# Gate rows gated over the dead decays, byte masks, the gate bias as a weight row, six weight tiles kept on chip, two norm rows spread on chip

**Profiler page.** One profiled execution on the slowest core, in us unless ns is written; L12 is line 12 of the kernel. 1 busy time (PEld: TensorE's weight loads), 2 busy tenths in 40 slices (PEclk: granted clock), 3 DMA queues, 4 the chain that ended last, 5 costly groups with the idle time before them and its releaser, 6 DMA issues.

```text
span 1561.8 us, 15344 instructions
## 1 busy us (share of the span) xinstructions
PE 1354.4 (87%) x4350; PEld 718.7 (46%) x4350; DVE 1063.8 (68%) x2675; ACT 651.1 (42%) x1705; POOL 598.3 (38%) x539
## 2 busy tenths in 40 slices
PE   8999979899777998889887999998988888887776
PEld 7886535445433554334343654444444344433322
DVE  4687677777777657767665566776676665566675
ACT  4664343333334455533333454544343423333332
POOL 0101344444454433344434333334444444444442
PEclk9999999999999999999999999999999999999999
DMA  7896999999999999999999999999999999999996
GB/s 264 288 366 232 421 421 400 422 421 421 422 421 422 421 422 422 423 422 420 422 421 407 421 422 423 422 399 423 413 417 410 422 412 421 422 419 416 414 420 273
DMA packets 99059, 627.44 MB, mean 402 GB/s; under 512 B 11088, under 2 KB 11360, under 8 KB 33440
## 3 DMA queue, kind: packets, MB, share of 16 engines
q0 software_dynamic: 75936, 544.49, 84.5%
q1 hardware_dynamic: 23040, 82.00, 13.4%
HBM read 625.39 MB, written 1.05 MB: 401 GB/s over the span
## 4 chain that ended last, share of the span: by engine, by line
DMA 37%; PE 36%; DVE 17%; issue 5%; ACT 3%; POOL 1%; ACTq 0%; POOLq 0%; DVEq 0%; SPq 0%
DMA row<-in_uv,ids 37%; PE psum L1391 35%; DVE row L1180 7%; ACT gate_diag L736 1%; POOL row L529 1%; ACT diag L746 1%; DVE look L1102 1%; DVE numbers L1107 1%; DMA row<-in_uv,half_ids 1%; DVE topi L1041 1%; PE psum L1452 1%; DVE scores L1033 0%; DVE topi L1030 0%; DVE candpos L1030 0%; DVE candpos L1041 0%
## 5 line engine op out<-in xcount | busy, mean ns | idle before, releaser
L1391 PE MATMUL psum<-row,diag 128*128 128x512 f32 x1978 | 946.5, 620 | 188.9 <-ACT diag L746 184.6
L1180 DVE SCALAR_TENSOR_TENSOR row<-row,hn 128x1024 f32<-128x1024 f32 x512 | 623.8, 1224 | 425.9 <-DMA row<-in_uv,ids 420.7
L529 POOL DMA_INDIRECT row<-in_uv,ids x508 | 578.3, 1138 | 868.6 <-PE psum L1391 760.7
L1391 PEld LDWEIGHTS psum<-row,diag 128*128 128x128 f32 x1978 | 368.1, 196 | 673.4 <-issue 371.3
L726 ACT ACTIVATE acted<-dots 128x2 f32<-128x2 f32 x256 | 52.0, 203 | 783.6 <-DVE row L1180 770.4
L746 ACT ACTIVATE diag<-gate_diag,acted 128x128 f32<-128x128 f32 x495 | 173.9, 386 | 0.1
L736 ACT ACTIVATE gate_diag<-consts,gate 128x128 f32<-128x128 f32 x495 | 168.6, 386 | 1.4 <-DVE gate L1172 0.8
L1391 PE MATMUL psum<-raw,hT_mix 128*128 128x512 f32 x152 | 71.4, 592 | 0.0
L1391 PEld LDWEIGHTS psum<-hT_query,raw 128*128 128x128 f32 x480 | 58.7, 193 | 13.5 <-issue 13.5
L882 DVE TENSOR_TENSOR tile_lo<-raw,tile_hi 128x1024 fp32r<-128x1024 f32 x32 | 39.2, 1224 | 29.9 <-ACT tile_hi L573 29.9
L1391 PE MATMUL psum<-hT_query,raw 128*128 128x128 f32 x480 | 58.9, 276 | 0.0
(11 more groups left out here) (238 smaller groups left out, 1099.5 us busy)
## 6 DMA issues: line engine op xcount, KB each, us to landing
raw<-in_a_in SPq DMA_DIRECT2D x32, 512.0 KB
raw<-in_w_q SPq DMA_DIRECT2D x32, 512.0 KB
raw<-in_b_rv SPq DMA_DIRECT2D x32, 512.0 KB
raw<-in_b_qk SPq DMA_DIRECT2D x16, 512.0 KB
row<-in_uv,ids POOLq DMA_INDIRECT x508
aout<-in_a_out SPq DMA_DIRECT2D x13, 512.0 KB, 7.4
early_q<-in_w_q SPq DMA_DIRECT2D x12, 512.0 KB, 8.4
raw<-in_b_out SPq DMA_DIRECT2D x6, 512.0 KB
```

Of the source, the lines that this page charges most:

```text
L529: pool.indirect_dma_start(rows[s][:, :], None, t[f"uv{l}"][:, :], bass.IndirectOffsetOnAxis(ids[:, h, g, k:k + 1], 0)).then_inc(row_loaded ...
L1180: dve.scalar_tensor_tensor(u, u, 1.0, hn[:, h, :], ALU.mult, ALU.mult, accum_out=dots[:, h, g, k:k + 1]).then_inc(dotted, 1)
L1391: return pe.matmul(o, a, b, start=start, stop=stop, skip_group_check=True)
```

**Old kernel.**

| what | value |
|---|---|
| time, median of 3 | 1560.76 us (1560.62 to 1562.68) |
| the profiled execution: its own time, its span | 1563.54 us, 1561.8 us |
| granted TensorE clock, mean | 0.972 |
| PE (TensorE matmul) busy | 1354.4 us (87%) |
| DVE (VectorE) busy | 1063.8 us (68%) |
| ACT (ScalarE) busy | 651.1 us (42%) |
| POOL (GpSimd) busy | 598.3 us (38%) |
| DMA | 627.44 MB, mean 402 GB/s |
| the chain that ended last | DMA 37%, PE 36%, DVE 17%, issue 5%, ACT 3% |

**Reference program.**

```python
def mixer_b(h, w_in, w_g2, b_g, norm_g, w_out):            # layer 1
    proj = h @ w_in
    q, k, v, r, g_lr = jnp.split(proj, [512, 1024, 2048, 3072], axis=-1)
    log_a = jax.nn.log_sigmoid((g_lr @ w_g2 + b_g).astype(f32)) / 16.0
    ...                                                     # o = causal attention of q, k, v with decays cumsum(log_a)
    o = rmsnorm(o, norm_g).reshape(B, L, 1024)
    o = o * jax.nn.silu(r)
    return o @ w_out

def peer(h, w_q, k1, k2, u_tab, v_tab):                     # after each mixer, per block of 128 tokens
    q = (xb @ w_q).reshape(128, 8, 256)
    ...                                                     # 8 heads: top 16 of 128 x 128 product keys -> eid, gate
    u_e = jnp.take(u_tab, eid, axis=0)
    act = jax.nn.gelu(jnp.einsum('thkd,td->thk', u_e, xb), approximate=False)
    v_e = jnp.take(v_tab, eid, axis=0)
    return jnp.einsum('thk,thkd->td', (gate * act).astype(xb.dtype), v_e)

def reference(x, ...):
    for i in range(2):
        x = x + mixer(rmsnorm(x, norm_mix[i]))
        x = x + peer(rmsnorm(x, norm_ffn[i]), ...)
    return rmsnorm(x, final_norm)
```

**Patch.**

- `KEPT` gains the tiles 2 and 3 of `b_rv` and 5 and 6 of `b_out`, `HELD` the tiles 12 and 13 of `w_q1` (head 6): each of the six is loaded once rather than twice. `b_rv` 2 is loaded ahead of layer 0's output weights, three others once queries 8 to 10 have used the places that they take, and head 6's tiles into the place of `gq`, `gk`, `gcum` and `ed0`, after the last decays of half 1. One semaphore stands for all seven kept tiles.
- The masks are bytes rather than 32-bit words (128 KB rather than 512 KB).
- The gate bias `b_g` is row 32 of `w_g2`, against a row of ones in `g_lrT`; the broadcast bias tile and its addition on VectorE go. `w_g2` now lies in a part of `qT` and is loaded at step 120, after layer 0's last scores.
- The norm rows loaded at steps 48 and 374 come as one row of 4 KB each; TensorE spreads them over the partitions by a product with a row of 1/16, and ScalarE copies them times 16.
- `r` stays in PSUM banks 0 and 1 until step `w` = 61: the copy on ScalarE goes, the sigmoid reads PSUM at `w` = 58 (before 51), and VectorE's gating at `w` = 61 (before 51) reads PSUM, waits for the last level of scores (issued by TensorE at `w` = 60) and writes where the decayed q and k were.
- Head 6's query of half 0 moves from `w` = 62 to 66 of the next block. The choice of a block's first head is spread over the steps 113 to 116. `dots` and `acted` have two sets rather than sixteen. The constants are loaded without the unused part.

```diff
-HELD = [("b_out", 0), ("b_out", 1), ("w_q1", 3)]
-KEPT = [("b_out", 2), ("b_out", 3), ("b_out", 4)]
+HELD = [("b_out", 0), ("b_out", 1), ("w_q1", 3), ("w_q1", 12), ("w_q1", 13)]
+KEPT = [("b_out", 2), ("b_out", 3), ("b_out", 4), ("b_rv", 2), ("b_rv", 3), ("b_out", 5), ("b_out", 6)]
+KEPT_PLACE = (26, 27, 28)
+KEPT_LATE = [i for i in range(len(KEPT)) if i < 3 or i >= len(KEPT) - len(KEPT_PLACE)]
-FIRST_RV, SIGMOID, SILU = 29, 48, 51
+FIRST_RV, SIGMOID, SILU = 29, 58, 61
...
 (sync)
             stage("a_in", AIN, RAW_SLOTS, N_AIN)
+            for i in range(len(KEPT)):
+                if i not in KEPT_LATE:
+                    sp.dma_start(kept[i][:, :], t[KEPT[i][0]][KEPT[i][1]]).then_inc(kept_loaded, 16)
...
+                if m == PLACE["b_rv", N_BRV - 1, 1]:
+                    sp.wait_ge(qk_decayed, 2 * (B_LEVELS + 1))
+                    for i in (3, 4):
+                        sp.dma_start(held[i][:, :], t["w_q1"][HELD[i][1]]).then_inc(held_loaded[HELD_LOADS[i]], 16)
...
 (gpsimd)
-                pool.dma_start(gain_row[:, :], t["gains"][i].partition_broadcast(P)).then_inc(gain_loaded[gain_loads[0]], 16)
+                if gain_loads[0] < len(gain_loaded) - 2:
+                    pool.dma_start(gain_row[:, :], t["gains"][i].partition_broadcast(P)).then_inc(gain_loaded[gain_loads[0]], 16)
+                else:
+                    pool.dma_start(gain_row[0:1, :], t["gains"][i:i + 1]).then_inc(gain_loaded[gain_loads[0]], 16)
...
                 if n == MASKS_AT:
                     pool.wait_ge(query_used, len(QUERIES))
                     pool.dma_start(masks[:, :, :], t["masks"]).then_inc(gla_loaded, 16)
+                    pool.wait_ge(scores_done[0], len(QUERIES) // 2)
+                    pool.dma_start(w_g2, t["w_g2"]).then_inc(gla_loaded, 16)
...
 (scalar)
+            def copy_gain(number, bank):
+                for d in range(2):
+                    act.wait_ge(gain_spread, 2 * number + d + 1)
+                    act.activation(gain_row[:, d * BANK:(d + 1) * BANK], psum[:, bank + d, :], ACT.Copy, scale=16.0).then_inc(gain_copied, 1)
...
                 if w == SIGMOID:
-                    act.wait_ge(br_copied, 2 * h + 2)
-                    act.activation(bo[:, :], br[:, :], ACT.Sigmoid).then_inc(sig_done, 1)
+                    act.wait_ge(weight_used, PLACE["b_rv", KB - 1, h] + 1)
+                    act.wait_ge(level_done, level_number(h, B_LEVELS))
+                    for half in range(2):
+                        act.activation(bo[:, half * BANK:(half + 1) * BANK], psum[:, half, :], ACT.Sigmoid).then_inc(sig_done, 1)
...
 (vector)
                 if w == SILU:
-                    dve.wait_ge(sig_done, h + 1)
+                    dve.wait_ge(sig_done, 2 * h + 2)
+                    dve.wait_ge(level_done, level_number(h, B_LEVELS + 1))
+                    for half in range(2):
+                        cols = slice(half * BANK, (half + 1) * BANK)
+                        dve.tensor_tensor(br[:, cols], psum[:, half, :], bo[:, cols], ALU.mult).then_inc(br_gated, 1)
+                    dve.wait_ge(br_gated, 2 * h + 2)
                     r3 = br[:, :].rearrange("p (g v) -> p g v", g=B_HEADS)
-                    after(did(dve.tensor_tensor(r3, r3, bnorm_row[:, :].unsqueeze(1).broadcast_to([P, B_HEADS, B_HV]), ALU.mult)))
-                    dve.tensor_tensor(br[:, :], br[:, :], bo[:, :], ALU.mult).then_inc(silu_done, 1)
+                    dve.tensor_tensor(r3, r3, bnorm_row[:, :].unsqueeze(1).broadcast_to([P, B_HEADS, B_HV]), ALU.mult).then_inc(silu_done, 1)
...
 (tensor)
+            def spread_gain(number, bank):
+                pe.wait_ge(gain_loaded[len(gain_loaded) - 2 + number], 16)
+                for d in range(2):
+                    product(psum[:, bank + d, :], tri16[0:1, :], gain_row[0:1, d * BANK:(d + 1) * BANK], start=True, stop=True).then_inc(gain_spread, 1)
...
-        "masks": np.stack(masks, axis=1).astype(np.uint32),
+        "masks": np.stack(masks, axis=1).astype(np.uint8),
```

More of the change, by code:

```diff
@@ L33 @@
 U32 = mybir.dt.uint32
+U8 = mybir.dt.uint8
 ALU = mybir.AluOpType
@@ L67 @@
 N_SMALL = 4
-N_GLA = 5
+N_GLA = 4
 EXPERTS = NK * NK
@@ L93 @@
 MASKS_AT = 120
+GAIN_ROWS = {112: (0, 6), 3 * PICKS - 8: (1, 0)}
 RAW_SLOTS = 4
@@ L125 @@
     + [("w_q1", c, 1) for c in (N_WQ - 2, N_WQ - 1, *range(N_WQ - 2))])
-HELD = [("b_out", 0), ("b_out", 1), ("w_q1", 3)]
-KEPT = [("b_out", 2), ("b_out", 3), ("b_out", 4)]
+HELD = [("b_out", 0), ("b_out", 1), ("w_q1", 3), ("w_q1", 12), ("w_q1", 13)]
+HELD_USES = [(3, 0), (12, 0), (13, 0), (3, 1), (12, 1), (13, 1)]
+HELD_LOADS = (0, 0, 1, 2, 2)
+KEPT = [("b_out", 2), ("b_out", 3), ("b_out", 4), ("b_rv", 2), ("b_rv", 3), ("b_out", 5), ("b_out", 6)]
+KEPT_PLACE = (26, 27, 28)
+G_ROWS = 33
+KEPT_LATE = [i for i in range(len(KEPT)) if i < 3 or i >= len(KEPT) - len(KEPT_PLACE)]
 WEIGHTS = [w for w in WEIGHTS if w[:2] not in HELD + KEPT]
@@ L140 @@
     [(0, g, PICKS + 104 + 6 * g) for g in range(2)] + [(0, 2 + i, 2 * PICKS + 3 * i) for i in range(4)]
-    + [(0, 6, 2 * PICKS + 62), (0, 7, 2 * PICKS + 93)]
+    + [(0, 6, 2 * PICKS + 66), (0, 7, 2 * PICKS + 93)]
     + [(1, 7, 2 * PICKS + 104), (1, 0, 2 * PICKS + 110)] + [(1, 1 + i, 3 * PICKS + 3 + 10 * i) for i in range(6)])
@@ L216, in sem @@
             return ctx.enter_context(nc.semaphore(name))
-        consts = sb("consts", [P, 3, P], align=64)
-        ident, iota, tri16 = consts[:, 0, :], consts[:, 1, :], consts[:, 2, :]
+        ident = sb("ident", [P, P], align=64)[:, :]
+        consts = sb("consts", [P, P + TOPK], align=64)
+        tri16, iota = consts[:, 0:P], consts[:, P:P + TOPK]
         keysT = sb("keysT", [P, 2, 2, NK])
@@ L246, in trunk @@
         gate = sb("gate", [P, TT, P_HEADS, TOPK])
-        dots = sb("dots", [P, TT, P_HEADS, TOPK])
-        acted = sb("acted", [P, TT, P_HEADS, TOPK])
+        dots = sb("dots", [P, 2, TOPK])
+        acted = sb("acted", [P, 2, TOPK])
         topv = sb("topv", [P, TT, 2, TOPK])
@@ L282, in trunk @@
         yT_other = [hn[:, 1, :].rearrange("p (a b) -> p a b", a=KB), scores[:, 1, 0:P_HEADS, :]]
-        (_, gq, gk, gcum, ed0, ed1, qe0, qe1, ke0, ke1, k_last, score_in, score_x, bv, br, bo, masks) = overlay([
+        (_, gq, gk, gcum, ed0, ed1, qe0, ke0, qe1, ke1, k_last, score_in, score_x, bv) = overlay([
             ("pad_rows", [P, ROW_SLOTS * 2 * D], F32),
@@ L290, in trunk @@
             ("qe0", [P, B_HEADS, P], F32),
+            ("ke0", [P, B_HEADS, P], F32),
             ("qe1", [P, B_HEADS, P], F32),
-            ("ke0", [P, B_HEADS, P], F32),
             ("ke1", [P, B_HEADS, P], F32),
@@ L297, in trunk @@
             ("bv", [P, TT, D], F32),
+        ])
+        (_, br, bo) = overlay([
+            ("pad_decays", [P, ROW_SLOTS * 2 * D + 5 * B_HEADS * P], F32),
             ("br", [P, D], F32),
             ("bo", [P, D], F32),
-            ("masks", [P, B_LEVELS + 1, P], U32),
         ])
@@ L304, in trunk @@
         early_q = [wide(place, f"early_q{j}", [P, TILE]) for j, place in enumerate(EARLY_PLACE)]
+        held_late = [wide(18, "held_q12", [P, TILE]), wide(19, "held_q13", [P, TILE])]
+        kept_wide = [wide(place, f"kept_wide{place}", [P, TILE]) for place in KEPT_PLACE]
         last_wide = wide(29, "last_wide", [P, TILE])
@@ L307, in trunk @@
         held = [scores[:, 1, 0:P_HEADS, :].rearrange("p a b -> p (a b)"), last_wide, scores[:, 1, P_HEADS:P_ROWS, :].rearrange("p a b -> p (a b)")]
-        kept = [sb(f"kept{i}", [P, TILE]) for i in range(len(KEPT))]
-        aout += kept
-        bg_row = sb("bg_row", [P, B_KEY])
+        held += held_late
+        kept = [sb(f"kept{i}", [P, TILE]) for i in range(len(KEPT) - len(KEPT_PLACE))]
+        aout += kept[:N_AOUT - len(AOUT_PLACE)]
+        kept += [kept_late for kept_late in kept_wide]
+        masks = sb("masks", [P, B_LEVELS + 1, P], U8)
         bnorm_row = sb("bnorm_row", [P, B_HV])
-        w_g2 = sb("w_g2", [B_RANK, B_KEY])
+        w_g2 = qT[0:G_ROWS, :, P:T]
         w_g = sb("w_g", [P, KB, B_RANK])
-        g_lrT = sb("g_lrT", [B_RANK, P])
+        g_lrT = sb("g_lrT", [G_ROWS, P])
         gain_cols = sb("gain_cols", [P, 2, KB])
@@ L338, in trunk @@
         other_used = sem("other_used")
+        gain_spread, gain_copied = sem("gain_spread"), sem("gain_copied")
         gain_applied, rstd_ready, first_ids_ready = sem("gain_applied"), sem("rstd_ready"), sem("first_ids_ready")
@@ L364, in trunk @@
         yT_other_ready = sem("yT_other_ready")
-        early_loaded, held_loaded, held_used = sem("early_loaded"), [sem(f"held_loaded{i}") for i in range(len(HELD))], sem("held_used")
-        kept_loaded = [sem(f"kept_loaded{i}") for i in range(len(KEPT))]
+        early_loaded, held_loaded, held_used = sem("early_loaded"), [sem(f"held_loaded{i}") for i in range(3)], sem("held_used")
+        kept_loaded = sem("kept_loaded")
         gates_ready, gate_spread, ids_ready, shifted, exps = (
@@ L376, in trunk @@
```

(115 more changed lines are left out.)

**After the run.** The kernel now needs 0.72% less time.

The changed kernel takes 1550.44 us, the median of 4 runs (1549.76 to 1550.62), against 1560.76 us. The two medians lie 10.3 us apart. The ratio on record is not their quotient (0.9934): it is 0.9928, with a 95% interval of 0.9916 to 0.9939, which puts the gain at 11.2 us of 1560.76, between 9.5 and 13.1. Forecast were 1549 us and a range of 1545.5 to 1554.

What follows compares the result with a forecast made beforehand. The prediction took the DMA engines to bound the kernel from about 160 to 1500 us. Its byte terms summed to 12.0 us less than 1560.8, about 1549 us, between 1545.5 and 1554 us 8 times in 10.

Steps and rivals of the forecast that it cites:

- Six tiles loaded once rather than twice: Weight tiles of 512 KB, within the DMA-bound stretch from 160 to 1500 us: 3.15 MB fewer, 7.5 us.
- Norm rows and masks: Same stretch: two of three norm rows shrink to 4 KB (1.04 MB), masks to 128 KB (0.39 MB); 3.4 us.
- The early load: One kept tile loaded while the DMA engines have room, at 120 to 160 us: another 0.52 MB or 1.2 us.
- The sum of 12.0 us: 11.0 us for 4.58 MB at 418 GB/s, plus 1.2 for the early load, less 0.2 for the gate weight.
- Work off the path: Removed copies and additions on ScalarE and VectorE, and four small matmuls added, count for nothing: no engine sets the pace.
- The new waits: VectorE's gating waits for TensorE's scores in both halves; GpSimd holds gathers at step 120 for the last query scores.
- holds of one or two rows: Gathers held at step 120 should be absorbed; the range's upper bound allows for part of it not being so.
- a gather that waits 9.5 us before the change: Gather waiting for its slot, read as leaving the DMA rate undropped; grounds for expecting holds to be absorbed.
- The strongest way to a slower end: Both gatings and the step 120 hold each drain nine slots for 9.5 us: costs 28 us, ends at 1577 us.

**Why the prediction was right.**

The prediction held: 1549 us forecast, 1550.44 measured, inside the range of 1545.5 to 1554. The main cause of the gain is the bytes. The kernel moves 622.58 rather than 627.44 MB. With all weight tiles, norm rows and masks streamed in full width again it takes 1562.3 us, no different from the kernel before (ratio 1.0006, 0.9996 to 1.0015), although the rest of the change is still in it.

**What bounds the kernel.** The forecast took the DMA engines as the limit from 160 to 1500 us, since they showed a share of 1.01 at 413 to 421 GB/s while TensorE was busy for 80 to 85% of it. This was right. After the change the stretch runs at 418 GB/s over all its 1340 us, as before. VectorE's waits for landing rows are still many and short (319 waits, none over 2.7 us). The Trainium skill, "DMA: Bandwidth & Descriptors", section "Where 436 GB/s comes from", has 16 ports at 435 GB/s together as the fabric's ceiling and says that between HBM and SBUF the HBM's side, about 358 GB/s, binds first. The trace agrees with the first, as no window of 10 us behind 160 us is over 428 GB/s, before or after. It differs from the second: 418 GB/s, nearly all of it read from HBM (620.53 of the 622.58 MB), held for 1340 us with one core at work. The measurement decides.

**The terms of the sum.** Six tiles loaded once rather than twice, with one put where the DMA engines have room, were to be worth 7.5 + 1.2 us. With these tiles alone streamed twice again the kernel took 1558.7 us, 8.2 us above the changed kernel's 1550.4. Norm rows and masks were to be worth 1.43 MB or 3.4 us; undoing them as well added 3.6 us. The early load was not tried by itself: its 1.2 us are part of the 8.2 and as large as the scatter of the runs, so they are not shown. The sum of 12.0 us lies inside the measured gain of 11.2 us (9.5 to 13.1). The medians of the first comparison give 10.3 us; whether the missing 1 to 2 us are a cost of the change or scatter is below what these runs resolve.

**Work off the path.** The forecast gave nothing for the copy of `r` (the gate rows), the bias addition and the matmuls and copies that spread the norm rows. With the bytes back, the removed copy and addition brought no gain. The spreading was undone only together with its bytes; if it cost anything, undoing both would have added less than the 3.4 us of the bytes, and it added 3.6. The forecast counted four matmuls for it; the trace records eight, of 0.59 us each.

**The new waits.** The forecast expected holds of one or two rows to be absorbed, and kept the upper bound open for less. It rested this on a gather that waits 9.5 us before the change "without the DMA rate dropping". That reading was wrong. The gather, the windows around it:

```profile
240.79 1.69 POOL L529 DMA_INDIRECT row<-in_uv,ids  x1 [9.49 <-PE psum L1391]
```

```profile
230.00:240.00 10.00, 4.86 (x13) 3.11 (x13) 7.60 (x13) 4.56 (x11) 1.00 (x2) 0.71 1.02 422
240.00:250.00 10.00, 10.00 (x31) 5.85 (x30) 8.28 (x21) 1.91 (x7) 6.40 (x6) 0.94 0.93 336
```

The rate holds during the wait and drops right behind it, to 336 GB/s for 10 us, by an estimate from these rows 2.0 us of DMA time. That the new waits cost nothing measurable was therefore not to be had from this row, and is in part luck.

The wait that came was also longer than forecast: 9.0 us at the second gating of `r`, the time in which 421 GB/s bring 3.6 rows of 1.05 MB, and 13.2 us in both. TensorE was without work for 4.9 us behind it, and the DMA rate was at 357 GB/s for 20 us after. Yet with the gating three steps later this wait was gone, the rate there was 413 GB/s, and the kernel took 1550.2 us, the same. The trace shows why VectorE lost nothing: its wait for TensorE took the place of waits for landing rows. Both kinds add up to 414.9 us with the gating early and to 415.6 us with it late. The strongest way to a slower end in the forecast, three stretches of 9.5 us each that cost 28 us, did not happen: one gating waited that long, the other 4.1 us, the gathers were held for 2.0 us at step 120, and no price of this could be measured.

The same holds for my first reading of the result. From the trace I put 2 to 5.5 us on this wait, by the dip of the DMA rate behind it, and the run refuted it. The reading took one dip for a loss of the whole. Added up over the 134 windows of 10 us between 160 and 1500 us, what is missing to 421.7 GB/s (undisturbed windows show 420 to 424) is 10.3 us in the profile before, 10.9 us after and 10.7 us with the gating later. With the tiles streamed twice it is 9.9 us, and with all bytes back 10.2 us. Each kernel has a handful of dips worth about 10 us together, in other places. Why their sum stays while their places move is not settled. One profile of each kernel was taken, so it is not known either how the dips move between executions of one kernel.

**What to carry to other kernels.**

When the DMA engines run full over a whole stretch, count the bytes that leave this stretch and divide by the rate of its rows; two such groups of terms here, 8.7 and 3.4 us, came out within half a microsecond of what undoing them cost, 8.2 to 8.5 and 3.6 us. A load moved from the full stretch to a place with room was counted like one that is left out; that fits these sums but was not tried alone. A conspicuous wait or a dip of the rate in one trace is not yet a cost: compare the whole stretch, look whether the engine would have waited for something else instead, or take the wait away and look at the time.

**What was not expected of the hardware.**

With nine rows of 1 MB in flight or in use, a stop of 9.0 us on VectorE, behind which ScalarE stood for 7.0 us, TensorE for 4.9 us and the gathers for 7.2 us, left no trace in the time (1550.2 us without it, 1550.4 with it). Without it ScalarE still stood for 6.6 us and TensorE for 3.5 us at this place, as VectorE waited for rows instead. In the 20 us of the stop the rate was still 407 GB/s; in the 40 us behind it, 357 and 391, with TensorE busy without a gap from 1050 to 1090 us.

Broadcasting a norm row of 4 KB to 128 partitions by DMA costs the queues the full 512 KB: the two rows and the masks, 1.43 MB by what lands on chip, cost 3.6 us together, as much as weights of that size would (1.43 MB at 421 GB/s is 3.4 us). The masks alone would account for 0.39 MB of it, 0.9 us by the same rate. The profile counts the rows in full as well: 627.16 MB with both back, 625.72 MB without. Spread by TensorE and ScalarE the same rows took eight matmuls and four copies, which the time does not show.
